# Sixteen squares and their adds moved into two residual loops of a two-block transformer kernel

## The edit

Scalar squares each tile right behind its high part. Vector adds the square of tile k - 2 right behind that tile's low part, inside the loop over tiles. Nothing else changes; the same operations run, in another order on two queues.

```diff
@@ scalar, boundary post0 -> norm1
             for k in range(KC):
                 act.wait_ge(res_done, k + 1)
                 u_hi("norm1", k)
-            for k in range(KC):
                 squares_after("norm1", k)
             diagonal("norm1")
@@ vector, post
                     if k >= 2:
                         u_lo(after, k - 2)
-                cols, q0 = norms[after][1], norms[after][3]
-                for k in range(KC):
-                    add_square(q0 + k, k == 0, width_of(cols))
+                        add_square(norms[after][3] + k - 2, k == 2, width_of(norms[after][1]))
                 rstd(after)
                 keep_rstd(after)
```

## The program it belongs to

```
def rmsnorm(x, g):
    y = x * rsqrt(mean(x * x, axis=-1) + EPS)
    return y * g

for layer in range(2):
    h = rmsnorm(x, pre_norm[layer])
    y = retention_or_attention(h) @ w_out[layer]
    x = x + rmsnorm(y, post_norm[layer])
# second block: h = concat(meta, x); h = h + 0.5 * swiglu(rmsnorm(h, ffn1_norm), ...)
```

## Baseline

| | us |
|---|---|
| median of 3 runs | 2071.51 |
| lowest, highest | 2068.78, 2074.17 |
| profiled execution | 2070.14 |
| its span | 2068.1 |
| TensorE busy | 2013.0 |
| Vector busy | 1093.9 |
| Scalar busy | 838.6 |
| GpSimd busy | 599.9 |

### Its profile

The page is one execution under the profiler, slowest core; times in us unless marked ns, Lnnn a source line. Parts: engine busy times, 40 slices in busy tenths (PEclk is TensorE's granted clock), DMA queues, the critical chain, the costliest instruction groups (busy, mean ns, idle before and its releaser), DMA issues. The chain is left out here.

```text
span 2068.1 us, 33871 instructions
## 1 busy us (share of the span) xinstructions
PE 2013.0 (97%) x14432; PEld 1760.6 (85%) x14432; DVE 1093.9 (53%) x1618; ACT 838.6 (41%) x1330; POOL 599.9 (29%) x207
## 2 busy tenths in 40 slices
PE   8999999999999999999999999999999999999998
PEld 6899888778977688999999878898777787999897
DVE  4400576236256737774656242266566556847473
ACT  6332222336456634452435344343222333444353
POOL 4443332444320134211202322034235243020202
PEclk9999999999999999999999999999999999999999
DMA  5323121222311121323232431132113121423331
GB/s 177 100 84 111 58 77 61 93 80 82 102 62 42 42 62 42 110 89 108 83 123 82 104 90 44 32 99 62 43 58 119 62 82 61 138 87 113 100 99 57
DMA packets 170062, 171.64 MB, mean 83 GB/s; under 512 B 16940, under 2 KB 160680, under 8 KB 169912
## 3 DMA queue, kind: packets, MB, share of 16 engines
q1 hardware_dynamic: 168508, 167.25, 25.8%
q10 hardware_dynamic: 1404, 2.23, 0.3%
HBM read 163.17 MB, written 6.29 MB: 82 GB/s over the span
## 5 line engine op out<-in xcount | busy, mean ns | idle before, releaser
L784 POOL TENSOR_TENSOR w_lo<-w_raw,w_hi 128x2048 fp32r<-128x2048 f32 (+2 forms) x117 | 493.7, 4223 | 1018.7 <-ACT w_hi L927 592.2
L2367 PE MATMUL ps<-u_hi,w_hi 128*128 128x512 f32 (+2 forms) x1480 | 477.1, 343 | 11.5 <-DVE sg L1867 3.3
L2367 PE MATMUL ps<-u_hi,w_lo 128*128 128x512 f32 (+2 forms) x1472 | 470.3, 339 | 0.0
L2367 PE MATMUL ps<-u_lo,w_hi 128*128 128x512 f32 (+2 forms) x1472 | 462.9, 339 | 1.0 <-DVE u_lo L1520 0.8
L2367 PEld LDWEIGHTS ps<-u_hi,w_hi 128*128 128x128 f32 x1480 | 267.7, 189 | 41.8 <-issue 5.5
L2367 PEld LDWEIGHTS ps<-u_lo,w_hi 128*128 128x128 f32 x1472 | 265.1, 189 | 31.2 <-DVE u_lo L1520 5.5
L2367 PEld LDWEIGHTS ps<-u_hi,w_lo 128*128 128x128 f32 x1472 | 266.6, 189 | 27.7 <-issue 0.5
L927 ACT ACTIVATE w_hi<-w_raw 128x2048 fp32r<-128x2048 f32 (+2 forms) x157 | 247.8, 1580 | 64.1 <-PE ps L2367 58.1
L2367 PE MATMUL ps<-hidden_hi,w_hi 128*128 128x264 f32 (+1 forms) x528 | 140.9, 321 | 1.3 <-DVE hidden_lo L1850 1.3
L2367 PE MATMUL ps<-hidden_lo,w_hi 128*128 128x264 f32 (+1 forms) x528 | 140.9, 321 | 0.0
L2367 PE MATMUL ps<-hidden_hi,w_lo 128*128 128x264 f32 (+1 forms) x528 | 140.6, 320 | 0.0
(11 more groups left out here) (423 smaller groups left out, 4010.6 us busy)
## 6 DMA issues: line engine op xcount, KB each, us to landing
w_raw<-in_w_in_a SPq DMA_DIRECT2D x22, 1024.0 KB, 5.2
w_raw<-in_ffn_w_gate SPq DMA_DIRECT2D x22, 1024.0 KB, 5.3
w_raw<-in_ffn_w_up SPq DMA_DIRECT2D x22, 1024.0 KB, 5.3
w_raw<-in_ffn_w_down SPq DMA_DIRECT2D x24, 768.0 KB, 4.5
w_raw<-in_w_in SPq DMA_DIRECT2D x17, 1024.0 KB, 5.3
w_raw<-in_w_out_a SPq DMA_DIRECT2D x8, 1024.0 KB, 5.1
w_raw<-in_w_kv SPq DMA_DIRECT2D x8, 1024.0 KB, 5.4
w_raw<-in_w_in_b SPq DMA_DIRECT2D x8, 1024.0 KB, 5.4
```

The costliest lines, as they stand in the source:

```text
L784: pool.tensor_tensor(WL[:, u % RAWS, part], RAW[:, u % RAWS, part], WH[:, u % SPLITS, part].bitcast(F32), ALU.subtract).then_inc(lo_done, 1)
L2367: return nc.tensor.matmul(o, a, b, start=start, stop=stop, **kw)
```

## A guess before measuring

The prediction took TensorE as the bound, busy 2013.0 of 2068.1 us. The two boundary loops (+13.8) and the clock (+1.7) made +15.5 us on 2071.5, so 2087.0 us, in a range of 2077 to 2091.

## Timing with the edit

The edit cost 0.64% of the run time.

| | before | changed |
|---|---|---|
| median, us (4 runs each) | 2071.82 | 2085.64 |
| lowest, highest | 2068.78, 2074.17 | 2082.39, 2086.06 |
| span of the profiled execution | 2068.1 | 2083.4 |

The ratio is 1.0064, with a 95% interval of 1.0052 to 1.0076: the change makes the kernel slower by 10.8 to 15.7 us, 13.8 by the medians. The forecast was 2087.0 us, in a range of 2077 to 2091.

A forecast was written before the change was run, and what follows sets the result against it.

The forecast's parts named there:

- Vector and GpSimd set the loop's pace, and the add takes turns with R: Boundary loops: both engines are full, and an add cannot run beside GpSimd's residual add; 1.28 us more a tile.
- The pitch: New loops, from one tile's tmp to the next: 0.60 + 0.75 + 1.15 + 0.56 - 0.07 = 2.99 us.
- The hand-run loop: First boundary, worked out: tmp of tile 3 starts 1.44 us later, tile 6's low part ends 6.86 later.
- The tail gives nothing back: Vector's tail at both boundaries: the adds were hidden beside TensorE's next chunk, so taking them away gives 0.
- Scalar's part is free: Boundary loops: each square behind its high part fits in the old 1.71 us a tile, so the term is 0.
- The first copy waits as the adds do: First boundary's loop: the copy ends 0.3 us after GpSimd's residual add of tile 2.
- One sign: TensorE at each boundary: it would be seen waiting for u_lo by 8 to 10 us.
- The delay of the column sums: Column sums after each loop: some 6.9 us later against the loop's start, +6.86 and +6.94 at the two boundaries.
- the clock, +1.7 us: End of each new loop: TensorE's low clock slows dense work, half a spell each, +1.7 us in all.
- Rival D: After each loop: TensorE comes out slow and falls again in the fills, two spells a boundary; 2092.1 us, chance 0.06.
- Rival B: Boundary loops: Vector keeps its turn from u_lo to the add; 2.32 us a tile, 2078.4 us, chance 0.13.
- rival C: Boundary loops: the add slips in beside the residual add, Vector alone sets 1.88 us a tile; 2073.9 us, chance 0.08.

The follow-up runs named there:

- small adds: The changed kernel with the seven adds of each boundary cut to 16 columns, still in the loop: 2078.4 us.
- adds in PSUM: The changed kernel with the running sum of squares in PSUM, so each add has one operand in SBUF: 2072.7 us.
- residual adds on Vector: The changed kernel with all eight residual adds of a loop on Vector and none on GpSimd: 2079.9 us.
- small adds in the tail: The kernel before with the seven adds of each boundary cut to 16 columns, still in Vector's tail: 2073.7 us.
- squares alone: The kernel before with only Scalar's squares moved behind their high parts, into eight buffers, adds left in the tail: 2071.1 us.
- two runs with an operand in PSUM: The adds in PSUM, and the kernel before with Scalar copying each high part to PSUM for u_lo to read: 2072.7 and 2067.0 us.

## Looking back

### Where the prediction was right, and where not

- **Vector and GpSimd set the loop's pace, and the add takes turns with R.** Shown by small adds (1.26 us for 16 columns), by adds in PSUM (0.69 us, pitch 1.86), and by residual adds on Vector.
- **The pitch.** Forecast 2.99 us, measured 2.95 at the first boundary and 2.99 at the second, where 0.02 more, 3.01, had been expected. Each term stands in the rows above: 0.60, 0.74, 1.14, 0.55, less 0.08.
- **The hand-run loop.** T(3) was to start 1.44 us later against T(0); it starts at 456.72, 5.29 us after T(0) of the changed kernel,

```profile
451.43 0.69 DVE L1530 TENSOR_TENSOR tmp<-proj_out,ps 128x512 f32<-128x512 f32 x1 [3.62 <-PE ps L2363]
```

  for 3.84 us (453.96 - 450.12) before,

```profile
450.12 0.69 DVE L1532 TENSOR_TENSOR tmp<-proj_out,ps 128x512 f32<-128x512 f32 x1 [3.61 <-PE ps L2367]
```

  so 1.45. The low part of tile 6 ends at 472.22, 18.39 us after the first high-part matmul, for 11.73: +6.66, forecast +6.86.
- **The tail gives nothing back.** The small adds in the tail show it, and the column sums of the changed kernel follow the chunk ahead of them as they did.
- **Scalar's part is free.** The squares alone show it.
- **The first copy waits as the adds do.** It took 1.51 us and ended 0.3 us after R(2), as expected; T(3), which stands behind it, started where the sum had it.

One sign came out smaller than forecast. TensorE was to wait for u_lo by 8 to 10 us a boundary; it waited 7.3 and 7.1. The delay of the column sums, 6.65 and 6.77 for 6.86 and 6.94, is the better measure, since in the rows a tile's matmuls fill 1.66 us of the pitch of 2.95, and not the 1.40 us of a full queue, and only the 1.29 us left over count as a wait.

The Trainium skill ("SBUF — State Buffer", Who interferes with whom) has it that a Vector instruction with at most one SBUF input, outside of certain fast modes, does not contend with GpSimd. By that rule, the two runs with an operand in PSUM agree: 0.69 us for the add in PSUM beside a running R against 1.77 in SBUF, 0.75 for u_lo against 1.18.

One step was wrong: **the clock, +1.7 us**. I had put TensorE's 47% in the new loops beside the 41% ahead of a fall in the earlier trace rows and charged half a low spell for each. The table by stretch of the changed kernel, with length, busy (count) of PE and the granted clock, says otherwise:

```profile
456.00:471.00 15.00, 8.80 (x34) 1.00 0.00 0
...
789.00:807.00 18.00, 11.58 (x85) 1.00 0.00 0
820.00:823.00 3.00, 1.16 (x4) 0.99 0.00 0
823.00:830.00 7.00, 5.56 (x26) 0.52 0.01 1
```

Over both loops the granted clock stayed at 1.00, the full 2.4 GHz, and so it did in the 13 us behind each. The fall comes after the second boundary, where TensorE waits its 3.3 us for Vector; it was there before the change as well, if shorter:

```profile
808.00:816.00 8.00, 4.95 (x29) 0.79 0.00 1
```

In the changed kernel's execution it is the low level for most of 7 us, but the squares alone, whose loops are those of before, show the same in their table:

```profile
808.00:816.00 8.00, 6.24 (x30) 0.57 0.00 1
```

So the loops brought no low spell, and the clock term was 0. I had also compared two different shares: 1.40 of 2.99 is work at the pitch of a full queue, while the rows count each matmul's duration, and by that count the new loop is 8.80 of 15 us, 59%. Without the term the sum is 13.8, and the forecast 2085.3, for 2085.6 measured and 13.8 us between the medians. That the profiled execution rose by 15.3 us where +15.5 had been summed up is luck: the 1.7 us of the clock stand there for 1.9 us that lie outside the loops. Rival D, the same term made larger, has nothing left for it.

Rival B (2.32 us a tile) and rival C (1.88) did not come about. C is what the adds in PSUM made true, at 1.86 us.

### What to carry to other kernels

Ahead of moving an operation into a loop, ask which engine's queue in that loop is full, and count it per pass; here work that was free in a tail cost 13.4 us in a loop. On Vector and GpSimd count two SBUF operands, as these runs show them, as a shared thing that one of them has at a time. A waiting GpSimd operation gets its turn between two such Vector operations: the second one pays GpSimd's whole operation, however small it is itself. Where both engines must run, put one operand of Vector's in PSUM, or give the whole job to Vector.

### What was not expected of the hardware

The wait does not shrink with the work: 16 columns took 1.26 us where 512 took 1.77, and adding 0.69 us of work per tile to Vector while taking GpSimd out made a tile 0.36 us shorter. And TensorE kept its full clock through 15 us in which it was busy for only 59% of the time by its rows.
